# Experts taken in order of their token count, with 192, 160 or 128 rows each, in the MoE stage of a one-core trunk kernel

### What does this kernel compute?

```python
def grouped_moe(h, w_router, b_router, w_gate, w_up, w_down):
    x = h.reshape(-1, shp[-1])
    scores = jax.nn.sigmoid(x.astype(jnp.float32) @ w_router.astype(jnp.float32))
    sel = scores + b_router.astype(jnp.float32)
    ...
    gidx = jnp.argmax(grp_score, axis=-1)
    ...
    _, top_idx = lax.top_k(jnp.where(in_grp, sel, -jnp.inf), TOP_K)
    ...
    hid = jax.nn.silu(jnp.einsum('nd,edf->nef', x, w_gate)) * jnp.einsum('nd,edf->nef', x, w_up)
    hid = hid * combine[..., None].astype(hid.dtype)
    out = jnp.einsum('nef,efd->nd', hid, w_down)
...
    x = x + g2 * grouped_moe(h2, w_router, b_router, w_gate, w_up, w_down)
...
y_prompt = rms_norm(xc, final_norm)
y_sample = rms_norm(xs, final_norm)
```

### What does the change do?

Each expert's count is taken from a product of its own, ahead of the positions, and experts are ranked by it on VectorE. Work goes by place in that ranking: places 0 to 5 have room for 192 rows, places 6 to 11 for 160, places 12 to 15 for 128. Lists, outputs and adds follow the places; a pair of the last tier has no shared tile (no gather, transposes, down products or adds for it). SyncE reads each expert's number from the ranking and issues its weight loads from there; the early loads of experts 0 and 1 are gone. Both experts of a pair now keep their own 128 rows first, the shared ones behind. In the last pair TensorE takes gate/up, down, gate/up, down, as in the others; the final normalization of the nine token tiles is spread into the last pair's work; the output tile of the last expert is not added in DRAM but summed in SBUF onto its gathered rows. A block on GpSimd clears and frees the semaphores of the middle stages.

```diff
@@ -65,12 +65,30 @@
 
 CAP = P + P // 2
 EXTRA = CAP - P
-REGION = TOK
+TIERS = ((0, CAP), (6, CAP - P // 4), (12, P))
+REGION = (TOK + CAP - P + CAP - 1) // CAP * CAP
 SLOTS = NE * REGION
 PAD = 2 * CAP
 PAIRS = NE // 2
 
-MAX_OVER = 2 * TOK // (CAP + 1)
...
@@ -970,6 +992,10 @@
                 sp.dma_start(out_m[1, :, None], mT[32:32 + MH, LAT:LAT + 1]).then_inc(out_stored, 16)
                 stored[0] += 32
                 sp.wait_ge(out_stored, stored[0])
+
+            @block.gpsimd
+            def _(pool):
+                nc.clear_and_free_semaphores(second_sems)
 
             @block.tensor
             def _(pe):
...
@@ -1661,9 +1696,9 @@
 
                 pe.wait_ge(r_in, 112)
                 pe.wait_ge(both_rdy, 1)
+                nc.tensor.matmul(ps[:, CNT:CNT + NE], ones, upto.rearrange("p (e t) -> p e t", e=NE)[:, :, NT - 1], start=True, stop=True).then_inc(cnt_mm, 1)
                 nc.tensor.matmul(ps[:, POS:POS + NEt], before, both, start=True, stop=False)
-                nc.tensor.matmul(ps[:, POS:POS + NEt], ones, upto, start=False, stop=True)
-                nc.tensor.matmul(ps[:, CNT:CNT + NE], ones, upto.rearrange("p (e t) -> p e t", e=NE)[:, :, NT - 1], start=True, stop=True).then_inc(pos_mm, 1)
+                nc.tensor.matmul(ps[:, POS:POS + NEt], ones, upto, start=False, stop=True).then_inc(pos_mm, 1)
                 pe.wait_ge(gates_moved, 1)
...
@@ -1979,6 +2017,21 @@
                 st.link(v.tensor_tensor(by_e(both), te(oh1), te(oh2), ALU.add))
                 v.tensor_tensor_scan(upto, restart, both, 0.0, ALU.mult, ALU.add).then_inc(both_rdy, 1)
 
+                dve.wait_ge(cnt_mm, 1)
+                pairs_of = lambda a, b: (bc(a[:, None, :], (P, NE, NE)), bc(b[:, :, None], (P, NE, NE)))
+                st.link(v.tensor_copy(cnt, ps[:, CNT:CNT + NE]))
+                st.link(v.scalar_tensor_tensor(out=key, in0=cnt, scalar=float(NE), in1=expert_rows[:, 2, :], op0=ALU.mult, op1=ALU.add))
+                st.link(v.tensor_tensor(larger, *pairs_of(key, key), ALU.is_gt))
+                st.link(v.tensor_reduce(place_of, larger, AX.X, ALU.add))
+                st.link(v.tensor_tensor(larger, *pairs_of(place_of, expert_rows[:, 1, :]), ALU.is_equal))
+                st.link(v.tensor_tensor(larger, larger, bc(expert_rows[:, 1:2, :], (P, NE, NE)), ALU.mult))
+                st.link(v.tensor_reduce(key, larger, AX.X, ALU.add))
+                v.tensor_copy(expert_at, key).then_inc(order_rdy, 1)
+                st.add(v.tensor_scalar(main_row, place_of, float(P), None, ALU.mult))
+                st.add(v.tensor_scalar(rest_row, place_of, -float(EXTRA), float((NE - 1) * P), ALU.mult, ALU.add))
+                st.add(v.tensor_scalar(less, place_of, float(TIERS[1][0]), float(TIERS[1][1] - TIERS[0][1]), ALU.is_ge, ALU.mult))
+                st.link(v.tensor_scalar(less2, place_of, float(TIERS[2][0]), float(TIERS[2][1] - TIERS[1][1]), ALU.is_ge, ALU.mult))
+                st.link(v.tensor_tensor(less, less, less2, ALU.add))
...
@@ -1461,26 +1497,25 @@
                         sp.wait_ge(x1_stored, 16 * (t + 1))
                         sp.wait_ge(h2_rdy, t + 1)
                         load_x(t + RING)
-                    if t == NT - RING:
-                        sp.wait_ge(mix_rdy, NT)
-                        load_gate_up(sp, w_even, 0, gu_ld[0])
-                        load_down(sp, w_even, 0, d_ld[0])
-                sp.wait_ge(o_mm, 2 * NT)
-                load_gate_up(sp, w_odd, 1, gu_ld[1])
-                load_down(sp, w_odd, 1, d_ld[1])
                 sp.wait_ge(x1_stored, 16 * NT)
                 for n in range(RING):
                     sp.wait_ge(h2_stored[n], 16 * NT // RING)
                 sp.wait_ge(lg_mm, NT)
                 sp.dma_start(g2, mod_row(5)).then_inc(f_in, 16)
                 sp.dma_start(fn, bass.AP(final_norm.tensor, 0, [[0, P], [1, D]])).then_inc(f_in, 16)
-                for m in range(1, PAIRS):
+                sp.wait_ge(order_rdy, 1)
+                for m in range(PAIRS):
+                    at = [sp.value_load(expert_at[0:1, 2 * m + odd:2 * m + odd + 1], min_val=0, max_val=NE - 1) for odd in range(2)]
                     for odd in range(2):
-                        sp.wait_ge(gu_mm, KF * (2 * m - 1 + odd))
-                        load_gate_up(sp, w_of[odd], 2 * m + odd, gu_ld[odd])
-                    sp.wait_ge(y_mm, 3 * m)
-                    for odd in range(2):
-                        load_down(sp, w_of[odd], 2 * m + odd, d_ld[odd])
+                        if m:
+                            sp.wait_ge(gu_mm, KF * (2 * m - 1 + odd))
+                        load_gate_up(sp, w_of[odd], at[odd], gu_ld[odd])
+                        if m == 0:
+                            load_down(sp, w_of[odd], at[odd], d_ld[odd])
+                    if m:
+                        sp.wait_ge(y_mm, FIRST_Y[m])
+                        for odd in range(2):
+                            load_down(sp, w_of[odd], at[odd], d_ld[odd])
                 sp.wait_ge(f_in, 32)
                 used = over_count(sp)
...
@@ -1392,23 +1421,30 @@
             at = 2 * KD * DF + k * D + half * BANK
             return w[:, at:at + BANK]
 
+        HAS_REST = [cap_of(2 * m) > P for m in range(PAIRS)]
+        XS = [(m, which) for m in range(PAIRS) for which in range(3) if which != 1 or HAS_REST[m]]
+        YS = [(m, which) for m in range(PAIRS) for which in range(3) if which < 2 or HAS_REST[m]]
...
@@ -1687,48 +1722,44 @@
                 def gate_up(e):
                     m, odd = divmod(e, 2)
                     pe.wait_ge(gu_ld[odd], 32 * (m + 1))
-                    pe.wait_ge(x_cp, 3 * m + 2 + odd)
+                    pe.wait_ge(x_cp, FIRST_X[m] + 1 + (1 if HAS_REST[m] else 0) + odd)
+                    cap = cap_of(e)
                     for f in range(KF):
                         if KF * e + f >= 2:
                             pe.wait_ge(hid_rdy, KF * e + f - 1)
                         for n in range(2):
                             for k in range(KD):
...
-                                last = nc.tensor.matmul(bank(f % 2)[:, n * CAP:(n + 1) * CAP], gate_w(w_of[odd], n, k, f),
-                                                        xT[:, k, odd * CAP:(odd + 1) * CAP], start=(k == 0), stop=(k == KD - 1))
+                                last = nc.tensor.matmul(bank(f % 2)[:, n * CAP:n * CAP + cap], gate_w(w_of[odd], n, k, f),
+                                                        xT[:, k, odd * CAP:odd * CAP + cap], start=(k == 0), stop=(k == KD - 1))
                         last.then_inc(gu_mm, 1)
...
@@ -1739,28 +1770,28 @@
                     if m == 0:
                         pe.wait_ge(rest_cp, 1)
                     gate_up(2 * m)
+                    down(2 * m)
                     if more:
-                        down(2 * m)
-                        turn_x(3 * m + 3)
+                        turn_x(FIRST_X[m + 1])
                     gate_up(2 * m + 1)
+                    if more and HAS_REST[m + 1]:
+                        turn_x(FIRST_X[m + 1] + 1)
+                    down(2 * m + 1)
                     if more:
-                        turn_x(3 * m + 4)
-                        down(2 * m + 1)
-                        turn_x(3 * m + 5)
-                    down_rest(m)
+                        turn_x(FIRST_X[m + 1] + 1 + (1 if HAS_REST[m + 1] else 0))
+                    if HAS_REST[m]:
+                        down_rest(m)
                 used = over_count(pe)
-                down(NE - 2)
-                down(NE - 1)
 
...
                 pool.wait_ge(y_added, 16 * ADDS)
-                for n, q in enumerate(range(3 * PAIRS - 3, 3 * PAIRS)):
+                for n, q in enumerate((NY - 2, NY - 1)):
                     pool.indirect_dma_start(xs[n], None, moe_sum, bass.IndirectOffsetOnAxis(row_ids[:, y_list(q):y_list(q) + 1], 0)).then_inc(last_in[n], 16)
                 pool.wait_ge(y_stored, 16 * NT)
-                for n, q in enumerate(range(3 * PAIRS - 3, 3 * PAIRS)):
+                for n, q in enumerate((NY - 2, NY - 1)):
                     pool.wait_ge(l_out, n + 1)
                     if n:
                         pool.wait_ge(last_stored, 16 * n)
                     pool.indirect_dma_start(y_all, bass.IndirectOffsetOnAxis(row_ids[:, y_list(q):y_list(q) + 1], 0), xs[n], None).then_inc(last_stored, 16)
...
                     sigmoids(2 * m)
                     if more:
-                        copy_x(3 * m + 3)
+                        copy_x(FIRST_X[m + 1])
+                    else:
+                        for t in range(6):
+                            square(t, 0)
+                        roots(0, 0)
+                        roots(1, 0)
                     sigmoids(2 * m + 1)
                     if more:
-                        copy_x(3 * m + 4)
-                        copy_x(3 * m + 5)
-                roots(0, 0)
-                roots(1, 0)
```

(142 more changed lines are left out.)

102 lines of the change are left out of this document (55 added, 47 removed).

### What did one profiled run look like?

The page is one execution under the profiler, slowest core; times in us unless marked ns, Lnnn a source line. Parts: engine busy times, 40 slices in busy tenths (PEclk is TensorE's granted clock), DMA queues, the critical chain, the costliest instruction groups (busy, mean ns, idle before and its releaser), DMA issues. The chain is left out here.

```text
span 1532.5 us, 16573 instructions
## 1 busy us (share of the span) xinstructions
PE 1360.5 (89%) x6666; PEld 955.7 (62%) x6666; DVE 533.3 (35%) x1264; ACT 297.2 (19%) x645; POOL 177.7 (12%) x138
## 2 busy tenths in 40 slices
PE   3899999999999999667699994799999999999990
PEld 2445445545677778547445554778787777878860
DVE  2211461111125676589433336321212122122152
ACT  5200000222004555333311111110000000001031
POOL 0100000000011100162000000602112021110111
PEclk9999999999997999789899995799999999999995
DMA  9694420113131200010522256369668596875943
GB/s 339 229 206 157 151 96 1 41 41 76 41 47 27 42 1 23 12 63 1 180 88 83 83 219 233 84 220 301 193 234 276 191 305 191 272 246 182 313 165 111
DMA packets 122347, 220.86 MB, mean 144 GB/s; under 512 B 40902, under 2 KB 50886, under 8 KB 122120
## 3 DMA queue, kind: packets, MB, share of 16 engines
q1 hardware_dynamic: 108491, 183.87, 36.5%
q0 software_dynamic: 10528, 35.82, 8.7%
q10 hardware_dynamic: 3248, 0.08, 0.1%
HBM read 188.07 MB, written 34.75 MB: 145 GB/s over the span
## 5 line engine op out<-in xcount | busy, mean ns | idle before, releaser
L1696 PEld LDWEIGHTS ps<-sb 128*128 128x128 f32 x2048 | 334.5, 191 | 5.7 <-issue 5.7
L1696 PE MATMUL ps<-sb 128*128 128x192 f32 x2048 | 337.9, 328 | 0.0
L553 PE MATMUL ps<-sb 128*128 128x512 f32 (+1 forms) x576 | 191.6, 494 | 3.7 <-PEq L236 3.7
L556 PE MATMUL ps<-sb 128*128 128x384 f32 (+1 forms) x576 | 175.0, 464 | 0.0
L553 PEld LDWEIGHTS ps<-sb 128*128 128x128 f32 x576 | 95.7, 193 | 101.9 <-issue 99.0
L556 PEld LDWEIGHTS ps<-sb 128*128 128x128 f32 x576 | 108.7, 190 | 66.8 <-DVE sb L627 2.6
L1627 PE MATMUL ps<-sb 128*128 128x512 f32 x288 | 134.5, 623 | 0.0
L2076 DVE TENSOR_TENSOR sb<-ps,sb 128x192 f32<-128x192 f32 x64 | 22.9, 357 | 295.1 <-ACT sb L1841 295.1
L1713 PE MATMUL ps<-sb 128*128 128x512 f32 x256 | 112.4, 593 | 0.0
L1540 POOL DMA_INDIRECT moe_sum<-sb x31 | 53.9, 1737 | 423.3 <-DVE sb L2094 356.2
L1627 PEld LDWEIGHTS ps<-sb 128*128 128x128 f32 x288 | 56.8, 203 | 65.7 <-issue 65.7
(11 more groups left out here) (301 smaller groups left out, 1411.9 us busy)
## 6 DMA issues: line engine op xcount, KB each, us to landing
sb<-in_w_gate SPq DMA_DIRECT2D x16, 2048.0 KB, 8.3
sb<-in_w_up SPq DMA_DIRECT2D x16, 2048.0 KB, 13.9
sb<-in_w_down SPq DMA_DIRECT2D x32, 1024.0 KB, 10.9
sb<-in_w_ada SPq DMA_DIRECT2D x12, 2048.0 KB, 18.9
sb<-in_w_in SPq DMA_DIRECT2D x7, 1536.0 KB, 6.7
sb<-in_x_all SPq DMA_DIRECT2D x18, 512.0 KB, 7.1
h_rows<-sb POOLq DMA_DIRECT2D x12, 512.0 KB, 5.4
moe_sum<-sb SPq DMA_DIRECT2D x9, 512.0 KB, 2.7
```

What stands on the lines that cost most here:

```text
L553: last = nc.tensor.matmul(bank(i % U_BANKS)[0:m, 0:tn], w[:, k, b * m:(b + 1) * m], hT[:, k, t0:t0 + tn], start=(k == 0), stop=(k == KD - 1))
L556: last = nc.tensor.matmul(bank(i % U_BANKS)[:, 0:m], hT[:, k, t0:t0 + P], w[:, k, 0:m], start=(k == 0), stop=(k == KD - 1))
L1696: last = nc.tensor.matmul(bank(f % 2)[:, n * CAP:(n + 1) * CAP], gate_w(w_of[odd], n, k, f), xT[:, k, odd * CAP:(odd + 1) * CAP], start=(k ...
```

### How long did it take before?

| | |
|---|---|
| median of 3 runs | 1532.44 us (1531.69 to 1537.74) |
| profiled execution | 1534.17 us, span 1532.5 us |
| busy share of the span: TensorE matmul, weight load, VectorE, ScalarE, GpSimd | 89%, 62%, 35%, 19%, 12% |
| granted TensorE clock, 1020 to 1440 us | 1.00 |
| DMA share in 60 us windows from 1020 us to 1440 us | 0.80, 0.78, 0.71, 0.71, 0.74, 0.72, 0.70 |
| GB/s in the same windows | 263, 262, 238, 229, 245, 239, 230 |
| issue to landing of a 2 MB gate and a 2 MB up load | 8.3 and 13.9 us |

### Did it help?

The kernel now needs 3.6% less time.

The changed kernel takes 1478.16 us, the median of four runs (1477.3 to 1481.28), beside 1534.47 us for the kernel before (four runs now, where the forecast started from the 1532.44 us of three): a ratio of 0.9636, 95% interval 0.9609 to 0.9663. That is 56 us less; the forecast was 1465 us with a range of 1448 to 1484 us. The profiled spans, 1532.5 and 1477.0 us, differ by 55.5 us.

The account below looks back on a forecast made before the run. The prediction took TensorE to bound the MoE stage: 60 us off TensorE plus 20 us off the end, minus 7 us at the start and 6 us of stalls, 67 us less, 1532 to 1465 us, range 1448 to 1484 us.

Parts of the forecast that it names:

- Smaller rooms on TensorE: MoE stage: shorter passes at 160 and 128 rows and two pairs without their shared tile take 60 us off TensorE.
- The floor of a pass: Gate/up: a pass cannot get shorter than its weight load; estimated 137 ns for 160 columns, 118 ns for 128.
- The start: Before gate/up: ranking ahead of the lists, and first weights sharing queues with the row gathers, give back 7 us.
- Stalls: Last pairs: about 46 us with the same 12 MB of weights, DMA share near 1; 6 us of stalls allowed.
- The tail: After the last down product: one tile scaled, summed in SBUF, normalized and scattered in 18 to 20 us, 20 us less.
- The rival of the forecast: Expert stage: one expert overflows its smaller tier, an extra chunk makes it about 1565 us; chance of slower 0.07.

### Why was the prediction right, and which terms were off?

The forecast was 67 us less, 1465 us, from 60 us of TensorE time, 20 us of tail, 7 us lost at the start and 6 us of stalls. The kernel became 56 us faster, 1478 us, faster and inside the range. The main cause is the one that was named: TensorE bounds the expert stage, and most of it is passes whose length follows the rows given to an expert. With eight of the sixteen experts back at 192 rows the kernel lost 41.1 of the 56 us. Some sizes were off: the stalls and the tail together came out 14 us worse than forecast and TensorE's time 2.5 us better, so the time landed in the upper part of the range, 13 us above the forecast.

**Smaller rooms on TensorE: 60 us forecast, 62.5 us found.** An expert's gate and up take 20.96 us at 192 rows, 17.55 us at 160 and 14.46 us at 128; six times 3.4 us and four times 6.5 us, and 16 us for the third tile of 128 rows, shared by the two experts of a pair, that two pairs no longer have. Giving eight of the sixteen experts 192 rows again and one pair its shared tile, with all else of the change kept, made the kernel 41.1 us slower (1519.24 us), where these numbers give 41.5 us. So nearly three quarters of the measured gain is shown to be this by a run of its own, and it passes to the end without loss.

**The floor of a pass.** The forecast took 118 ns for a pass of 128 columns, from 16-column passes of 116 ns; it took 113 ns, and over 512 such passes this is the 2.5 us by which the forecast was short. The Trainium skill, page "TensorE: Matmul & The Clock Gate", section "LDWEIGHTS (loading the stationary operand)", states a weight load of columns / 1.2 in ns, whatever the rows; for 128 columns that is an estimate of 107 ns. The trace agrees roughly: 113 ns with 128 moving columns and 116 ns with 16, so a fourth tier with fewer rows could not be expected to shorten a pass much. No run tried one.

**The start: 7 us forecast, 6.9 us found** (first gate/up at 978.5 instead of 971.6 us): 4.0 us of ranking ahead of the lists of rows, 2.9 us of a gather that shares the queues with the first weights. The split is read from the two traces and was not tried.

**Stalls: 6 us forecast, 15 us found; this is the first term that was mis-sized.** The reasoning was that pairs of 46 us with 12 MB of weights fill the queues and make TensorE wait. The pair before the last took 43.3 us with a DMA share of 0.83 and no wait. The loss came in the last pair alone, 12.8 us between the second and third group of the last expert's passes, 0.6 us for down weights, and 1.8 us because the 64 passes behind the gap took 9.0 instead of 7.2 us, at a granted clock of 0.50 right after it and 1.00 from 1440 us on. The final normalization of nine token tiles had been put ahead of the last expert's sigmoids on ScalarE and products on VectorE, and both streams are taken in order. With that work moved behind the sigmoids and products, and the tail in the other order too, TensorE ran through without the gap, ended 15.5 us earlier, and the kernel took 1470.68 us. With the last pair's 4 MB of down weights not loaded and the order kept, the gap was 7.1 us, because ScalarE's wait for the first token tile fell from 9.24 to 2.67 us; the work between that tile's square and TensorE's restart took 18.2 us both times. So the gap has two parts that need each other: the order puts the last expert behind the token tiles, and full queues bring these late. The late tiles make up some 9 us of the 12.8 us, and about 4 us would stay if they were there at once, an estimate from the two traces (12.8 - 9.2 and 7.1 - 2.7 us); changing the order takes away all of it. The queues were full: the share was 1.00 at 400 GB/s from 1409 to 1424 us. The Trainium skill, page "DMA: Bandwidth & Descriptors", section "Bandwidth", has 425 GB/s for a 16 MB load; these 400 GB/s of mixed transfers are near it.

**The tail: 20 us forecast, 15 us found; the second mis-sized term.** From TensorE's end to the end of the span it was 40.1 us and is 24.9 us, not the 18 to 20 us of the forecast. The forecast summed only the last tile's own chain and overlooked two serial orders: VectorE makes that tile behind a row tile that waits for its gather, 7.7 us after TensorE's end, and the second scatter waits for the landing of the first. With only the first order turned round the tail was 22.0 us and the kernel 1475.60 us, and then the rows of the second scatter stood ready for 3 us. Taking these off the 22.0 us gives 19 us, the forecast's chain. That the rest of the 15 us comes from one tile less and from the sum in SBUF is read from the two traces; no run put the old tail back.

Added up: 62.5 + 15.2 - 6.9 - 15.2 = 55.6 us, against 55.5 us between the two profiled spans. The rival of the forecast, an expert that overflows its room, did not occur: the trace has the 27 adds into the sum that the kernel makes without an overflow (four for each of six pairs, two for each of two, less the last tile's), and no extra chunk. The inputs are fixed, so this says nothing of other counts.

### What carries over to other kernels?

When a stage is bound by TensorE, cut the rows that are only padding, and read the worth from whole groups of passes at each size, not from the mean of one. When work that waits for a transfer is moved "under" a matmul stage, look at what stands behind it in the in-order streams of ScalarE and VectorE: here the gap showed as TensorE waiting for an instruction of VectorE, though the first wait was ScalarE's for a transfer. And for the last tile, follow each engine's order up to it; a chain summed by durations alone is too short.

### What was not expected of the hardware?

After 12.8 us without a matmul TensorE came back at a granted clock of 0.50 and took 9.04 us for 64 passes that take 7.2 us at 1.00, while the same passes without the gap before them took their full-clock time. Behind the gap of 14.0 us that the kernel with eight experts back at 192 rows has, they took 10.25 us.

And one kernel, the one that doesn't load the last pair's down weights, took 1463.4 to 1475.9 us in four runs, a spread of 12.5 us. In its profiled execution the stages ahead of the expert stage, which no edit here touches, were done 7.1 us earlier than in the changed kernel's; what made the rest of the spread is not known, since only one execution of a kernel has a trace. Two of the effects here are smaller than that, so such effects have to be counted from a common point in the trace.
